# Order of two VectorE tasks in the nine steps of a gated recurrence: low part of a weight tile, and decay factors of a level

**Profiler page.** How to read it: one execution, slowest core, us unless ns; L and a number is a source line. 1 busy time by engine, 2 the same in 40 slices (tenths; PEclk the granted TensorE clock), 3 DMA queues, 4 the chain that set the end, 5 groups by cost and what they waited for, 6 DMA issues and landing times.

```text
span 1320.9 us, 19118 instructions
## 1 busy us (share of the span) xinstructions
PE 1164.7 (88%) x8196; PEld 1057.4 (80%) x8196; DVE 754.6 (57%) x930; ACT 546.3 (41%) x746; POOL 0.2 (0%) x4
## 2 busy tenths in 40 slices
PE   4879888587999988956889999996999889999996
PEld 2779777387998878954789998886987589999886
DVE  2564557555775446266575665485343567656466
ACT  4562326334443334375443333344454433333342
POOL 0000000000000000000000000000000000000000
PEclk7788999888999997987989999998999989999998
DMA  9522661322555535410235555535431035545540
GB/s 385 220 84 103 278 255 65 128 84 108 192 184 188 195 139 207 152 65 0 81 122 182 192 182 185 192 120 201 161 121 72 17 124 180 184 172 187 191 160 32
DMA packets 28276, 200.98 MB, mean 152 GB/s; under 512 B 3104, under 2 KB 3616, under 8 KB 5024
## 3 DMA queue, kind: packets, MB, share of 16 engines
q1 hardware_dynamic: 26624, 190.30, 39.1%
q10 hardware_dynamic: 1568, 9.46, 1.9%
HBM read 198.70 MB, written 1.05 MB: 151 GB/s over the span
## 4 chain that ended last, share of the span: by engine, by line
PE 69%; DVE 16%; ACT 7%; DMA 5%; issue 2%; SPq 0%; DVEq 0%; ACTq 0%
PE bank L543 20%; PE bank L548 20%; PE bank L549 20%; DMA raw<-wstream 5%; DVE w_lo L1414 4%; DVE hT_lo L1432 2%; PE bank L688 2%; ACT w_hi L1035 2%; DVE hT_hi L1431 1%; PE bank L681 1%; PE bank L943 1%; PE bank L771 1%; PE bank L942 1%; PE bank L655 1%; DVE x_res L1864 1%
## 5 line engine op out<-in xcount | busy, mean ns | idle before, releaser
L1414 DVE TENSOR_TENSOR w_lo<-raw,w_hi 128x2048 fp32r<-128x2048 f32 (+1 forms) x159 | 358.4, 2257 | 191.2 <-ACT w_hi L1035 181.7
L1035 ACT ACTIVATE w_hi<-raw 128x2048 fp32r<-128x2048 f32 (+1 forms) x159 | 299.5, 1886 | 314.5 <-PE bank L543 271.1
L543 PE MATMUL bank<-hT_hi,w_hi 128*128 128x256 f32 (+1 forms) x1360 | 392.2, 288 | 17.4 <-DVE w_lo L1414 12.4
L548 PE MATMUL bank<-hT_lo,w_hi 128*128 128x256 f32 (+1 forms) x1360 | 388.7, 286 | 0.0
L549 PE MATMUL bank<-hT_hi,w_lo 128*128 128x256 f32 (+1 forms) x1360 | 388.3, 286 | 0.0
L543 PEld LDWEIGHTS bank<-hT_hi,w_hi 128*128 128x128 f32 (+1 forms) x1360 | 263.7, 194 | 23.5 <-DVE w_lo L1414 14.1
L548 PEld LDWEIGHTS bank<-hT_lo,w_hi 128*128 128x128 f32 (+1 forms) x1360 | 263.7, 194 | 0.1
L549 PEld LDWEIGHTS bank<-hT_hi,w_lo 128*128 128x128 f32 (+1 forms) x1360 | 263.4, 194 | 0.2
L543 PE MATMUL bank<-w_hi,hT_hi 128*128 128x256 f32 (+2 forms) x544 | 160.7, 295 | 24.6 <-DVE hT_lo L1432 10.5
L548 PE MATMUL bank<-w_lo,hT_hi 128*128 128x256 f32 (+2 forms) x544 | 157.7, 290 | 0.0
L549 PE MATMUL bank<-w_hi,hT_lo 128*128 128x256 f32 (+2 forms) x544 | 157.4, 289 | 0.0
(11 more groups left out here) (263 smaller groups left out, 1107.7 us busy)
## 6 DMA issues: line engine op xcount, KB each, us to landing
raw<-wstream SPq DMA_DIRECT2D x179, 1024.0 KB, 4.8
arena<-prow ACTq DMA_DIRECT2D x2, 2560.0 KB, 11.4
x_res<-x ACTq DMA_DIRECT2D x1, 1024.0 KB, 15.2
rows<-prow ACTq DMA_DIRECT2D x2, 512.0 KB, 23.7
out<-x_res SPq DMA_DIRECT2D x1, 1024.0 KB, 4.0
const_sb<-const ACTq DMA_DIRECT2D x1, 872.0 KB, 19.3
raw<-wstream SPq DMA_DIRECT2D x1, 768.0 KB, 4.5
raw<-wstream SPq DMA_DIRECT2D x1, 544.0 KB, 3.8
```

The costliest lines, as they stand in the source:

```text
L543: ins = mm(o, a[0], b[0], start=start, stop=False)
L548: mm(o, a[0], b[1], start=False, stop=False)
L1035: A(w_hi[n % HI][:, 0:m], raw[:, slot % RAW, 0:m], ACT.Copy).then_inc(weights_rounded, 1)
L1414: V.tensor_tensor(w_lo[slot][:, 0:m], raw[:, slot, 0:m], w_hi[n % HI][:, 0:m].bitcast(F32), ALU.subtract).then_inc(weights_split, 1)
```

**Starting point.**

| What | Value |
|---|---|
| median of 3 runs (lowest to highest) | 1324.61 us (1323.05 to 1327.02) |
| profiled execution: its own time, its span | 1322.73 us, 1320.9 us |
| TensorE matmul busy | 1164.7 us (88%) |
| VectorE busy | 754.6 us (57%) |
| ScalarE busy | 546.3 us (41%) |
| chain that ended last, by engine | TensorE 69%, VectorE 16%, ScalarE 7%, DMA 5% |
| TensorE busy and granted clock, 111.16 to 126.64 us (step 2) | 15.48 us of 15.48, 0.74 |
| the same, 162.50 to 174.80 us (a step) | 10.90 us of 12.30, 1.00 |
| the same, 187.60 to 200.00 us (step 8) | 8.88 us of 12.40, 0.86 |

**Computes.**

```python
proj = h @ w_in[l]
(hq, hf, hi, hg, sq, sk, sv, iq, ik, iw, cu) = jnp.split(proj, offsets, axis=-1)
o_a = hgrn2_mixer(hq, hf, hi, hg, lower_bounds[l], hg_onorm_w[l])
...
G = jnp.cumsum(gc, axis=-2)
diff = G[:, :, :, None, :] - G[:, :, None, :, :]
decay = jnp.exp(jnp.where(causal[:, :, None], diff, NEG_BIG))
A = jnp.einsum('bhik,bhijk,bhjk->bhij', qc, decay, kc)
```

**Change tried.** In each turn of VectorE's loop the call that makes the tile's low part is moved ahead of the call that makes the level's factors. Nothing else is changed.

```diff
             for lv in range(2, 9):
                 if lv + 1 <= 8:
                     decay_args(lv + 1)
+                lo_ahead(STEP_TILES[lv], 0 if lv >= 3 else 1, SPLIT_NO["sqk.0"] if lv < 3 else SPLIT_NO["hi.1"])
                 decay_factors(lv)
-                lo_ahead(STEP_TILES[lv], 0 if lv >= 3 else 1, SPLIT_NO["sqk.0"] if lv < 3 else SPLIT_NO["hi.1"])
                 decay_sum(lv - 1)
```

**Outcome.** Change in run time: +1.9%.

The changed kernel takes 1349.94 us (median of 4 runs, 1348.27 to 1353.47) against 1323.83 us for the kernel before in the same runs (median of 4, 1321.57 to 1327.02). The ratio is 1.0188 with a 95% interval of 1.016 to 1.0216: slower by about 25 us by the ratio, 26.1 us by the medians. The profiled execution took 1349.03 us, with a span of 1347.2 us.

The account below looks back on a forecast made before the run. Bound by a closed ring of load, rounding, low part and projection, not VectorE's throughput: 12.2 us (steps 4 to 7), about 2.1 (step 8) and 4.9 (step 2) sum to 19.2, plus 1 for the clock: 1345 us, range 1338 to 1353.

Parts of the forecast that it names:

- The low part gains nothing: VectorE in the steps: the change cannot start a low part sooner, since VectorE already idles 4.03 us for ScalarE's high part.
- factors and level enter the ring: Steps 4 to 8: factors (1.29 us) and level (1.79 us) join the load-to-projection loop; 12.2 us for 4 to 7.
- Step 2: Level 2 on TensorE: its factors wait for another step's tile, ending at 116.05 us where the level began at 111.16; costs 4.9 us.
- The term that was mis-sized: the clock: TensorE in the steps: longer idling may make some levels run slower; 1 us added, range left wider upward.
- step 8: Step whose level has half the products: about 2.1 us more; its clock of 0.86 after a longer wait was the warning.
- the price at full clock: Factors and level in steps 4 to 7: about 3.05 us each, 12.2 us together, before any allowance for a lower clock.
- The way to a time that is not slower: Step 2's lower clock (0.74) goes away and the stage behind waits for something else: 1324 us; faster 0.01, within 0.3% 0.03.

**Why the prediction was right, and which term was too small.**

The prediction said that the kernel gets slower, by 20 us to 1345 us, with a range of 1338 to 1353 us; it measured 1349.94 us, inside the range. It gave one mechanism: the level and its factors, until then done while the low part was awaited, would have to wait for the low part and so lengthen every step. The runs bear it out.

**The low part gains nothing.** The prediction read VectorE's idle time ahead of the low part as proof that the low part waits for ScalarE's high part and not for VectorE. After the change the low part of step 5 still starts when the high part ends, after 9.12 us of idleness where there were 4.03.

**The main cause: factors and level enter the ring.** In each of these steps the load of a tile, its rounding, its low part and the projection's first product form a ring, since that product lets the next load start. Before, factors and level were done inside the ring's wait; after, the level waits for factors made behind the low part, and the projection stands behind the level. The nine steps grew from 105.81 to 133.27 us, and what follows them kept its length (1121.4 and 1122.1 us). With TensorE's waits filled the steps took 119.58 us, so about half of the growth is the level in the ring and half TensorE's lower clock. When TensorE alone was changed, so that it does the level behind the projection, the kernel with VectorE's new order took 1319.61 us and its steps 102.78 us; with the old order the steps took 102.88 us. In the steps VectorE's order thus costs nothing but this wait, and the fall of TensorE's clock that follows it.

**Step 2.** The prediction priced this step at 4.9 us, because level 2's factors wait for another step's tile. The way from level 0 to step 4 grew by 5.39 us, and with level 2 alone back in the old order it was 0.05 us off the old length. The level waited 4.95 us, as priced. That the whole came out so near is partly luck: level 2 then took 1.64 us longer, at a clock of 0.57, and level 3 1.13 us less, and the prediction had priced neither.

**The term that was mis-sized: the clock.** The prediction took a level at the full clock, 1.79 us, priced steps 4 to 7 at 3.05 us each (its own terms, 1.29 and 1.79 us, make 3.08) and step 8 at 2.1 us, and added 1 us in all for a lower clock. Measured, the four periods grew by 18.86 us (4.7 us each) and step 8 by 3.21 us, because levels 4 to 7 ran at the half clock throughout and took 3.78 us. When TensorE was kept at work with unused products during the wait, these levels took 2.05 us at the full clock, and the four periods grew by only 10.79 us (2.7 us each) against before. So the price at full clock, 12.2 us, was a little high, and the clock was worth 8.07 us in these four periods alone, where 1 us was allowed for everything; the errors have opposite signs, and the clock's is the larger. In step 8 the growth with the waits filled was 0.87 us, but there the kernel before ran part of its products at the half clock, so this is less than the price at full clock. In the whole stage the unused products saved 13.69 us, and by the medians the kernel fell from 1349.94 to 1340.24 us.

The lower clock was foreseen as a risk and not as the rule, although the trace before had what was needed. A step held 1.40 us of idle time (12.30 less 10.90); the level's 1.79 us no longer fill the wait, and the factors' 1.29 us lengthen it. That gives 4.48 us, an estimate from these rows; the levels of steps 4 to 7 waited 4.12 to 4.71 us. And two rows of TensorE before show work behind such waits, level 0 and the projection of step 8 (start us, us, engine, line, operation, tiles, idle before and who ended it):

```profile
93.70 3.75 PE L655 MATMUL bank<-arena 128*128 128x128 f32 x16 [7.03 <-DVE arena L1646]
...
190.99 0.58 PE L543 MATMUL bank<-w_hi,hT_hi 128*128 128x256 f32 x1 [3.04 <-DVE w_lo L1414]
```

The granted clock of both is 0.50.

**The way to a time that is not slower** had two halves: that the low clock of step 2 goes away, and that the stage behind hides the delay. The first half came about in part: level 3 took 1.98 us after 3.11 before, but level 2 went the other way, from 1.79 to 3.43 us. The second did not: the first products behind the steps start 25.58 us later, and the span ends 26.3 us later.

**What to carry to other kernels.**

When an engine waits for a tile that arrives late, the work that it does before that wait is free as far as it fits into the wait, and the same work placed behind it is paid in full; before two calls are swapped, see which of them the engine already idles for. Then follow what the later one releases: here it was not VectorE's 1.3 us that counted but TensorE, whose next work in its program stood behind the level. And when a wait on TensorE grows, look for a row of the same kernel where it waited as long, price the work behind at the clock that this row shows, or give TensorE other work that is ready, as the levels behind the projection did.

**What the runs showed of the hardware.**

A wait of 4.1 to 5.0 us ahead of every moved level was followed by a level at a granted clock of 0.50 (0.57 in step 2), in step after step; products that nobody uses, put into that wait so that 0.25 us of it were left in step 4, held the clock at 1.00 through the level and made the kernel 9.7 us faster by the medians. In the kernel before, waits of 1.35 to 1.65 us ahead of the projections of steps 4 to 7 were followed by a clock of 1.00, and the 3.04 us in step 8 by 0.50. The Trainium skill, page "TensorE: Matmul & The Clock Gate", section "HAM oscillation — how this bites in real kernels", tells of a loop in which the wait for each tile's load throws the array back to half rate for every tile. The traces agree, though the wait here is for VectorE's factors and not for a load: 3.78 us for each of levels 4 to 7 with the wait, 2.05 us without.

Work without use can shorten a kernel, and here by more than expected: the waits of six levels hold 34 products each, up to 10.6 us were expected of them, and the stage is 13.69 us shorter with them.
